# A two-layer decoder step on one core: conditioning vectors accumulated by column sets in TensorE's four strips and block-transposed on VectorE, and one gate vector moved from the attention stage into the first MLP

## Chip, cores and metric

One core of a Trainium2 chip. The metric is the device time of one execution in microseconds (us), and the median over runs where several are given.

## What is computed

The reference is one inference step of a two-layer trunk (model width D = 2048) for a prompt of 256 tokens and 8 samples of 8 tokens, 320 tokens in all. Cut to what matters here:

```
def ada_modulate(c, w, b):                       # c: (rows, D), w: (D, 3 D)
    m = jax.nn.silu(c) @ w + b
    shift, scale, gate = jnp.split(m[:, None, :], 3, axis=-1)

for layer in range(2):
    shift, scale, gate = ada_modulate(c, ada_mix_w[layer], ada_mix_b[layer])
    h = rmsnorm(x, norm_mix[layer]) * (1 + scale) + shift
    y = even_mixer(h) if layer == 0 else odd_mixer(h)     # even: attention and RG-LRU
    x = x + gate * y
    shift, scale, gate = ada_modulate(c, ada_mlp_w[layer], ada_mlp_b[layer])
    h = rmsnorm(x, norm_mlp[layer]) * (1 + scale) + shift
    x = x + gate * (jnp.square(jax.nn.relu(h @ w1[layer])) @ w2[layer])
```

The four `ada` matrices (2048 x 6144, f32, 50 MB each) are multiplied by only nine vectors c: one of the prompt and eight of the samples. This conditioning work is what the change touches. All other matrices are multiplied by 320 tokens.

## The kernel before

**Layout and precision.** Activations lie transposed, features on partitions, 320 tokens in the free dimension. Weights come in chunks of 512 rows x 256 columns (512 KB) into `raw`; ScalarE writes the high part `w_hi`, VectorE the remainder `w_lo` (`split`), and TensorE does three products for each tile (hi*hi, hi*lo, lo*hi; 24 matmuls of 320 columns for a chunk). Four chunks fill a pair of output tiles (`pair`). `raw`, `w_hi`, `w_lo` have four slots each, so ScalarE and VectorE run up to four chunks ahead of TensorE. Each engine runs its own instruction list in the order in which the code writes it; semaphores join them. SP issues all weight loads in one queue, in order.

**Conditioning.** The nine vectors, silu applied and padded to 32 columns, are the stationary operand `cs[:, k, :]` (128 rows x 32 columns) for row tile k of 16. A group is 512 columns of an `ada` matrix. Tile k goes to strip k % 4 of the array, that is to 32 of the 128 PSUM partitions of the bank `acc`, so that after 16 tiles each strip holds the sum over its four tiles (`ada_tile_in`). Then ScalarE copies the bank to `ares` (`ada_out`), TensorE adds the four strips and transposes in one go with a constant matrix (`fold`, four matmuls with 9 columns), and VectorE adds the bias and writes `mod` (`ada_bias`). A matrix has 12 groups: shift is groups 0 to 3, scale 4 to 7, gate 8 to 11.

**Where it is done.** Matrices are numbered 0 (mix, layer 0), 1 (MLP, layer 0), 2 (mix, layer 1), 3 (MLP, layer 1).

- Matrix 0, groups 0 to 9: in the opening, before and among the first products.
- "Turns" (two `pair`s, eight chunks) of the input projection and of the first MLP each take one group in four bursts of 1 MB (`narrow`, one buffer; four matmuls a burst) and one fold: matrix 0 groups 10 and 11 and matrix 1 groups 0 to 3 in the input projection (six turns), then 20 groups in the first MLP, five of the eight turns of each of its four blocks (`turn_with_ada`).
- The attention stage, which uses no large weights, takes 12 groups from `wide_later` (eight slots of 512 KB, on the room of `w_hi` and `w_lo`): groups 4 to 7 of matrix 1 in the 17 rounds of query and key normalisation (the qk rounds), groups 8 to 11 (the gate) over the eight heads of prompt attention, and groups 0 to 3 of matrix 2 over the eight samples of sample attention.

**Order in prompt attention.** For head h TensorE does the scores of head h + 2, two chunks of `wide_later`, the transposes of the weights of h, two more chunks, the products with the values, and after every second head a fold. VectorE scales the scores into `p_s` (L1458), which has two buffers and so waits for the transposes of head h - 2, and normalises them (ends with L1480).

**Order in sample attention.** POOL loads the cache pages of sample b + 2 (keys once `s_keys(b)` has read the buffer, values once sample b is done). TensorE: scores, `s_keys(b + 1)`, weights, values, with four chunks of `wide_later` among them.

Of the kernel before, what the change touches and what calls it, by code (L numbers as in the profile page):

```python
# [30 lines left out]
WIDE = 8  # L31
FIRST = 7
NARROW = 4
GROUPS = 3 * D // GCOLS
# [104 lines left out]
def trunk_kernel(nc, A, O):  # L139
    with ExitStack() as ctx:  # L140
# [33 lines left out]
        wide_later = at("wide_later", RW, [P, WIDE, 2, GCOLS])  # L174
# [77 lines left out]
        acc = aux[:, 1, :]  # L252
        folded = mm[:, 2, 1, 448:448 + 4 * NC]

        def first_slot(n):

            n %= FIRST
            return wide_first[:, n] if n < FIRST - 2 else narrow[:, 2 * n - 2 * (FIRST - 2):2 * n - 2 * (FIRST - 2) + 2, :]

# [46 lines left out]
        ada_copied, fold_done, mod_ready = sems("ada_copied fold_done mod_ready")  # L306
# [50 lines left out]
        def _(sp):  # L357
# [22 lines left out]
            def ada_wide(a, g):  # L380

                for k in range(8):
                    slot = KW.off % WIDE
                    if not (isinstance(KW.now, int) and KW.now < WIDE):
                        sp.wait_ge(wide_used, KW.now - (WIDE - 1))
                    sp.dma_start(wide_later[:, slot], ada_slab(ADA[a], k, g * GCOLS)).then_inc(wide_in[slot], 16)
                    KW.up()
# [17 lines left out]

            def matrix(W, pairs, first=0):
                with looped(sp, first, pairs, {K: 4}) as j:
                    load_quad(slab(W, 0, j * COLS))
# [3 lines left out]
            def w_in_turns(first, last, a, g0, after):  # L412

                with looped(sp, first, last, {K: 8, KN: 4}) as j:
                    turn_with_ada(slab(W_IN, 0, j * (2 * COLS) + COLS), a, j + (g0 - first),
                                  slab(W_IN, 0, (j + 1) * (2 * COLS)))
                turn_with_ada(slab(W_IN, 0, last * (2 * COLS) + COLS), a, last + (g0 - first), after)
# [48 lines left out]
            def feed_with_ada(b, a, g0, after):  # L466

                W1, W2 = mlp_weights(0)
                with looped(sp, 0, 3, {K: 8, KN: 4}) as j:
                    turn_with_ada(slab(W1, 0, b * D + j * (2 * COLS) + COLS), a, g0 + j,  # L470
                                  slab(W1, 0, b * D + (j + 1) * (2 * COLS)))
                turn_with_ada(slab(W1, 0, b * D + 7 * COLS), a, g0 + 3, inward(W2, b, 0))
                turn_with_ada(inward(W2, b, 1), 2, b + 4, inward(W2, b, 2))
                with looped(sp, 3, KT // 2, {K: 4}) as j:
                    load_quad(inward(W2, b, j))
# [4 lines left out]
            feed_with_ada(0, 2, 8, D)  # L480
            with looped(sp, 1, BLOCKS - 1, {K: 64, KN: 20}) as b:
                feed_with_ada(b, 3, b * 4 - 4, (b + 1) * D)
            feed_with_ada(3, 3, 8, None)
# [75 lines left out]
        def _(act):  # L559
            K, G, U, AG, AF, AW, AN = Tally(), Tally(), Tally(), Tally(), Tally(), Tally(), Tally()  # L560
# [17 lines left out]
            def ada_out(wide=False, opening=False):  # L578
# [3 lines left out]
                elif wide:  # L582
                    act.wait_ge(wide_used, AW.up(8))
# [125 lines left out]
            def turns_with_ada(n):  # L709

                with looped(act, 0, n, {K: 8, AG: 1, AN: 4}):
                    split(6)
                    ada_out()
                    split(2)

            def mlp(last, groups=0):
# [8 lines left out]
                def block_(ahead):  # L725
                    if groups:
# [1420 lines left out]
```

## Time and profile before

| | |
|---|---|
| median of 3 runs | 3193.6 us (3185.76 to 3196.08) |
| the profiled execution | 3191.07 us, its span 3189.3 us |
| TensorE busy | 3101.5 us, 97% of the span |
| VectorE busy, ScalarE busy | 46%, 35% |
| mean granted TensorE clock | 0.986 of full |
| data moved | 624.37 MB, mean 196 GB/s |
| input projection and opening | 0 to 421.7 us |
| qk rounds / prompt attention / sample attention | 421.7 to 478.5 / to 537.5 / to 621 us |
| output projection, first MLP | 629 to 767 us, 774 to 1790 us |
| odd mixer, second MLP | 1810 to 2257 us, 2271 to 3171 us |

Times of the trace count from the start of the span. Busy shares are of the whole span; a stage can be bound by something else than the engine that is busiest over all.

### The profile page before, as it was taken

How to read it: one execution, taken by the hardware profiler on the slowest of the kernel's cores; microseconds unless marked ns; L12 is line 12 of the kernel's file. 1: busy time of each engine (PE TensorE's matmuls, PEld its weight loads, DVE VectorE, ACT ScalarE, POOL GpSimd, SP SyncE). 2: the span in 40 equal slices, each digit the busy share in tenths (PEclk: the TensorE clock that was granted, in tenths of full speed). 3: DMA queues.
4: the chain of work that ended last, by engine and by line, in shares of the span. 5: the costliest groups of instructions: out<-in, count | busy, mean ns of one | idle time of the engine just before them, and what ended most of it. 6: DMA issues, size and time to landing. Idle time of an engine off the chain costs nothing.

```text
span 3189.3 us, 54574 instructions
## 1 busy us (share of the span) xinstructions
PE 3101.5 (97%) x21299; PEld 2845.2 (89%) x21299; DVE 1476.2 (46%) x2075; ACT 1105.6 (35%) x1345; POOL 29.6 (1%) x55
## 2 busy tenths in 40 slices
PE   8999998999999999999999999999899999999998
PEld 4888854598899889889889899999899999999998
DVE  3556544356334334334335545555544444444443
ACT  3334343234332333333332433333433333333332
POOL 0000000100000000000000000000000000000000
PEclk9999998999999999999999999999999999999999
DMA  9987789745765774775775344444344444444443
GB/s 329 336 272 230 238 321 347 275 140 166 252 216 167 256 235 160 239 243 163 231 240 182 126 148 148 151 148 150 121 151 149 147 151 147 149 151 147 149 151 105
DMA packets 507991, 624.37 MB, mean 196 GB/s; under 512 B 17728, under 2 KB 403521, under 8 KB 507524
## 3 DMA queue, kind: packets, MB, share of 16 engines
q1 hardware_dynamic: 499840, 595.66, 57.4%
q0 software_dynamic: 6112, 22.84, 1.9%
q10 hardware_dynamic: 1926, 4.24, 0.4%
q8 instruction: 86, 1.41, 0.2%
q14 instruction: 27, 0.22, 0.0%
HBM read 617.13 MB, written 5.54 MB: 195 GB/s over the span
## 4 chain that ended last, share of the span: by engine, by line
PE 93%; DVE 2%; DMA 2%; issue 2%; ACT 1%; POOL 0%; POOLq 0%; SPq 0%; ACTq 0%; DVEq 0%
PE mm L1652 86%; PE aux L1652 6%; DMA wide_later<-in_ada_mlp_w 1%; PE mm L1785 1%; DMA wide_first<-in_ada_mix_w 1%; DVE tmp L1046 0%; DMA kpage<-in_cache_k 0%; DVE h_lo L1072 0%; PE aux L2009 0%; DVE tmp L1062 0%; DVE tmp L1065 0%; DVE p_s L1458 0%; DVE w_lo L978 0%; ACT ares L588 0%; DVE p_s L1480 0%
## 5 line engine op out<-in xcount | busy, mean ns | idle before, releaser
L978 DVE TENSOR_TENSOR w_lo<-raw,w_hi 128x1024 fp32r<-128x1024 f32 x752 | 919.5, 1225 | 1345.8 <-ACT w_hi L571 1344.3
L571 ACT ACTIVATE w_hi<-raw 128x1024 fp32r<-128x1024 f32 x752 | 795.0, 1058 | 1704.9 <-PE mm L1652 1704.9
L1652 PE MATMUL mm<-h_hi,w_hi 128*128 128x320 f32 x3712 | 1168.7, 315 | 25.7 <-DVE h_lo L1072 18.2
L1652 PE MATMUL mm<-h_hi,w_lo 128*128 128x320 f32 x3712 | 1152.3, 310 | 0.0
L1652 PE MATMUL mm<-h_lo,w_hi 128*128 128x320 f32 x3712 | 1152.0, 310 | 0.0
L1652 PEld LDWEIGHTS mm<-h_hi,w_hi 128*128 128x128 f32 x3712 | 701.6, 189 | 125.4 <-issue 93.6
L1652 PE MATMUL mm<-u_hi,w_hi 128*128 128x320 f32 x2304 | 714.0, 310 | 0.0
L1652 PE MATMUL mm<-u_hi,w_lo 128*128 128x320 f32 x2304 | 711.9, 309 | 0.0
L1652 PE MATMUL mm<-u_lo,w_hi 128*128 128x320 f32 x2304 | 711.9, 309 | 0.0
L1652 PEld LDWEIGHTS mm<-h_lo,w_hi 128*128 128x128 f32 x3712 | 702.4, 189 | 0.1
L1652 PEld LDWEIGHTS mm<-h_hi,w_lo 128*128 128x128 f32 x3712 | 701.7, 189 | 0.0
L1652 PEld LDWEIGHTS mm<-u_hi,w_hi 128*128 128x128 f32 x2304 | 432.4, 188 | 13.4 <-issue 13.4
L1652 PEld LDWEIGHTS mm<-u_lo,w_hi 128*128 128x128 f32 x2304 | 432.5, 188 | 0.0
L1652 PEld LDWEIGHTS mm<-u_hi,w_lo 128*128 128x128 f32 x2304 | 432.4, 188 | 0.0
L1652 PE MATMUL aux<-narrow,cs 128*32 128x512 f32 x920 | 129.7, 607 | 5.6 <-issue 5.6
L1297 DVE TENSOR_TENSOR u_lo<-mtmp,u_hi 128x640 f32 x64 | 52.8, 826 | 67.0 <-ACT u_hi L722 67.0
L722 ACT ACTIVATE u_hi<-mtmp 128x640 f32 x64 | 47.3, 739 | 98.5 <-DVE mtmp L1294 98.5
L1652 PE MATMUL aux<-wide_later,cs 128*32 128x512 f32 x384 | 76.7, 650 | 2.9 <-DMA wide_later<-in_ada_mlp_w 2.9
L1236 DVE SCALAR_TENSOR_TENSOR xT<-mm,mod,xT 128x256 f32 (+1 forms) x160 | 69.3, 475 | 0.0
L1652 PEld LDWEIGHTS mm<-const,ares 128*128 128x128 f32 x384 | 48.5, 194 | 14.0 <-issue 13.8
L1652 PE MATMUL mm<-const,ares 128*128 128x9 f32 x384 | 47.8, 252 | 8.6 <-ACT ares L588 8.2
L1294 DVE TENSOR_TENSOR mtmp<-mtmp 128x640 f32<-128x640 f32 x64 | 52.4, 819 | 0.0
(273 smaller groups left out, 1140.0 us busy)
## 6 DMA issues: line engine op xcount, KB each, us to landing
raw<-in_mlp_w SPq DMA_DIRECT2D x512, 512.0 KB, 3.6
narrow<-in_ada_mlp_w SPq DMA_DIRECT2D x64, 1024.0 KB, 5.2
raw<-in_w_in_odd SPq DMA_DIRECT2D x96, 512.0 KB, 3.6
raw<-in_w_in_even SPq DMA_DIRECT2D x80, 512.0 KB, 6.7
narrow<-in_ada_mix_w SPq DMA_DIRECT2D x40, 1024.0 KB, 5.2
wide_later<-in_ada_mlp_w SPq DMA_DIRECT2D x64, 512.0 KB, 8.7
wide_first<-in_ada_mix_w SPq DMA_DIRECT2D x58, 512.0 KB, 8.5
raw<-in_w_out_even SPq DMA_DIRECT2D x32, 512.0 KB, 3.4
```

The lines of the kernel that those rows point to most:

```text
L571: fn(w_hi[:, slot], raw[:, slot], ACT.Copy).then_inc(hi_ready, 1)
L722: fn(u_hi[:, bass.ds(j, 2), :], mtmp[:, r], ACT.Copy).then_inc(u_hi_ready, 1)
L978: v.tensor_tensor(w_lo[:, slot], raw[:, slot], w_hi[:, slot].bitcast(F32), ALU.subtract).then_inc(lo_ready, 1)
L1236: ins = v.scalar_tensor_tensor(x, mm[:, r, m, 0:SEQ], g, x, ALU.mult, ALU.add)
L1294: v.tensor_tensor(mtmp[:, r], mtmp[:, r], mtmp[:, r], ALU.mult).then_inc(u_val, 1)
L1297: v.tensor_tensor(u_lo[:, bass.ds(j, 2), :], mtmp[:, r], u_hi[:, bass.ds(j, 2), :].bitcast(F32), ALU.subtract).then_inc(u_ready, 1)
L1652: return nc.tensor.matmul(out, lhsT, rhs, start=first, stop=last)
L1785: return nc.tensor.transpose(out, in_, const[0:rows, 0:rows])
```

## The change

1. **Column sets.** A part is a third of a matrix (shift, scale or gate: 2048 columns, what four groups were). Row tile k of a part is one load of 128 rows x 2048 columns (1 MB, 8 KB for each partition, where it was 2 KB pieces). It meets the same `cs[:, k, :]` four times, once in each strip, and strip s takes the columns t * 128 + s * 32 + i (t of 16, i of 32): runs of 32 values at a step of 128. All 16 row tiles accumulate in the same bank, so a part needs one bank and no sum over strips. Number and shape of the matmuls stay (64 for a part, 32 x 512).
2. **Block transpose.** VectorE transposes the bank in blocks of 32 x 32 into `ares`, which puts every value on the partition where `mod` wants it, and one instruction scales, adds the bias and writes 144 values a partition. ScalarE's copy and TensorE's fold are gone from all groups but the first 12.
3. **Gate of matrix 1** moves from prompt attention, which now has no conditioning work, to block 0 of the first MLP. The MLP's blocks take parts (1, gate), (2, scale), (3, shift), (3, scale) in the four turns of their first half, and the gates of matrices 2 and 3, a quarter of each in every block, in the first two turns of the second half, in two banks of their own that accumulate over the four blocks. That is six turns of a block with bursts, where it was five.
4. TensorE's loop over the four blocks of the first MLP is written out.
5. `wide_later` has four slots of 1 MB.

```diff
-WIDE = 8
+WIDE = 4
+        acc_gate, acc_last = mm[:, 2, 1, :], mm[:, 2, 0, :]
-        MOD_READY = [8, 24, 48, 48]
+        MOD_READY = [8, 14, 21, 21]
...
+        def ada_rows(W, row, part):
+            return W[bass.ds(row, P), bass.ds(part * D, D)]
...
-            ada_wide(1, 4)
-            with looped(sp, 5, GROUPS, {KW: 8}) as g:
-                ada_wide(1, g)
-            with looped(sp, 0, 4, {KW: 8}) as g:
-                ada_wide(2, g)
+            ada_wide(1, 1)
+            ada_wide(2, 0)
...
+            feed_with_ada(0, 1, 2, D)
+            feed_with_ada(1, 2, 1, 2 * D)
+            feed_with_ada(2, 3, 0, 3 * D)
+            feed_with_ada(3, 3, 1, None)
...
+            def ada_part(a, part, bank, *done):      # VectorE
+                dve.wait_ge(*done)
+                dve.wait_ge(mod_ready, AG.now)
+                AG.up()
+                AT.up()
+                v.transpose(ares[:, :], bank).then_inc(ada_turned, 1)
+                dve.wait_ge(ada_turned, AT.now)
+                bias = vec[:, bass.ds(part * KT + ADA_B[a], KT)].unsqueeze(2).broadcast_to([P, KT, NC])
+                v.scalar_tensor_tensor(mod[:, a, bass.ds(part * KT, KT), :],
+                                       ares.rearrange("p (t c) -> p t c", c=32)[:, :, 0:NC], 0.5, bias, ALU.mult, ALU.add
+                                       ).then_inc(mod_ready, 1)
...
+                    if part is not None:             # VectorE, between the halves of a block
+                        NU.up(16)
+                        ada_part(*part, acc, narrow_used, NU.now)
...
+                if h == 0:                           # VectorE, prompt attention
+                    ada_part(1, 1, acc, wide_used, KT)
...
+            def part_tile(bank, k, row):             # TensorE
+                cols = row.rearrange("p (t s i) -> p s t i", s=4, i=32)
+                for n in range(4):
+                    strip = slice(32 * n, 32 * n + 32)
+                    ins = mul(bank[strip, :].rearrange("p (t i) -> p t i", i=32), cs[:, k, :], cols[:, n], k == 0, k == KT - 1)
+                return ins
...
-                ada(range(4 * r, 4 * r + 2))         # TensorE, p_values of prompt attention
-                ada(chunks[2:])
-                if r:
-                    fold()
...
+                for b in range(BLOCKS):              # TensorE, first MLP
+                    pe.wait_ge(ada_turned, b + 3)
+                    turn_with_part(h_hi, h_lo, acc, 0, h_inputs(count),
+                                   ((pair_free, G.now + 1), lambda: (pair_free, G.now + 2)), R)
```

TensorE in prompt attention, head 1 of the kernel before and what follows it. `mm<-pj` are the scores of head h + 2, `const,p_s` the transposes of the weights, `p_t,vtok` the products with the values, `const,ares` the fold:

```order
L1652 MATMUL mm<-pj 128x128
L1652 MATMUL mm<-pj 128x256
L1652 MATMUL mm<-pj 128x128
L1652 MATMUL mm<-pj 128x256
L1652 MATMUL aux<-wide_later,cs 32x512 x4
L1785 MATMUL mm<-const,p_s 128x128 x3
L1652 MATMUL aux<-wide_later,cs 32x512 x4
L1652 MATMUL aux<-p_t,vtok 128x128 x3
L1652 MATMUL mm<-const,ares 128x9 x4
```

The same engine and place now:

```order
L1660 MATMUL mm<-pj 128x128
L1660 MATMUL mm<-pj 128x256
L1660 MATMUL mm<-pj 128x128
L1660 MATMUL mm<-pj 128x256
L1813 MATMUL mm<-const,p_s 128x128 x3
L1660 MATMUL aux<-p_t,vtok 128x128 x3
```

The eight conditioning matmuls of a head and the fold of every second head are gone from between the scores and the values.

TensorE at the end of a block of the first MLP before: the last product, then two branches, the inner loop's and the loop's over the blocks, which goes back to the first burst of the block:

```order
L1652 MATMUL mm<-u_hi,w_lo 128x320
L129 REGISTER_ALU
L129 COMPARE_AND_BRANCH
L129 REGISTER_ALU
L129 COMPARE_AND_BRANCH
```

And now, where the first burst of the next block (`narrow`) follows in the list:

```order
L1660 MATMUL mm<-u_hi,w_lo 128x320
L129 REGISTER_ALU
L129 COMPARE_AND_BRANCH
L1660 MATMUL aux<-narrow,cs 32x512 x4
L1660 MATMUL mm<-h_hi,w_hi 128x320
```

The jump back over a whole block is gone; only the inner loop's branch is left.

VectorE at the start of prompt attention now: the scores of head 0, the transpose and the bias of part (1, scale), and the scores of head 1. Before, there was nothing between the two heads' scores:

```order
L1468 SCALAR_TENSOR_TENSOR p_s<-mm,const 128x768
L1471 TENSOR_REDUCE small<-p_s 128x2
L1472 TENSOR_REDUCE small<-p_s 128x2
L1031 STREAM_TRANSPOSE ares<-aux 128x512
L1034 SCALAR_TENSOR_TENSOR mod<-ares,vec 128x144
L1468 SCALAR_TENSOR_TENSOR p_s<-mm,const 128x768
```

These two instructions are all that VectorE has for a part; before, each of its four groups had one addition of 36 values (L1033).

## Rows read from the trace of the kernel before

**Rows 1.** Page, part 1: busy time, share, instructions.

```profile
PE 3101.5 (97%) x21299; PEld 2845.2 (89%) x21299; DVE 1476.2 (46%) x2075; ACT 1105.6 (35%) x1345; POOL 29.6 (1%) x55
```

**Rows 2.** Windows view: stretch, length, busy of each engine, clock, DMA share, GB/s.

```profile
421.70:478.50 56.80, 50.72 (x272) 22.91 (x272) 30.74 (x69) 31.09 (x84) 2.54 (x4) 0.96 1.03 378
478.50:537.50 59.00, 48.24 (x295) 22.87 (x296) 29.10 (x84) 23.50 (x84) 4.27 (x8) 0.81 1.00 368
550.00:600.00 50.00, 48.02 (x602) 27.46 (x598) 19.93 (x72) 9.36 (x17) 10.53 (x20) 1.00 1.01 380
1281.00:1440.00 159.00, 159.00 (x1092) 140.10 (x1088) 60.32 (x64) 52.24 (x57) 0.00 (x0) 1.00 0.77 250
```

**Rows 3.** Chain, first MLP: start, length, work and instructions of each piece.

```profile
829.18 8.12 PE mm L1652 x56
...
838.29 7.23 PE mm L1652 x48
845.52 1.00 PE aux L1652 x8
```

**Rows 4.** Chain, second MLP.

```profile
2271.51 899.40 PE mm L1652 x6120
```

**Rows 5.** Waits of PE, 780 to 1780 us: total, times, longest.

```profile
PE aux L1652 <- issue: 5.6, 3, 2.0
```

**Rows 6.** Timeline of PE in the qk rounds: start, length.

```profile
445.06 1.06 PE L1652 MATMUL aux<-wide_later,cs 128*32 128x512 f32 x8
...
447.66 1.07 PE L1652 MATMUL aux<-wide_later,cs 128*32 128x512 f32 x8
...
449.56 1.03 PE L1652 MATMUL mm<-const,ares 128*128 128x9 f32 x8
...
451.16 1.07 PE L1652 MATMUL aux<-wide_later,cs 128*32 128x512 f32 x8
```

**Rows 7.** Timeline of DVE in prompt attention; brackets: idle before.

```profile
482.15 0.95 DVE L1458 SCALAR_TENSOR_TENSOR p_s<-mm,const 128x768 f32<-128x768 f32 x1
...
487.04 0.96 DVE L1458 SCALAR_TENSOR_TENSOR p_s<-mm,const 128x768 f32<-128x768 f32 x1 [1.07 <-PE mm L1785]
...
511.59 0.95 DVE L1458 SCALAR_TENSOR_TENSOR p_s<-mm,const 128x768 f32<-128x768 f32 x1
...
516.02 0.96 DVE L1458 SCALAR_TENSOR_TENSOR p_s<-mm,const 128x768 f32<-128x768 f32 x1 [0.72 <-PE mm L1785]
...
529.42 0.75 DVE L1480 SCALAR_TENSOR_TENSOR p_s<-p_s,small 128x128 f32<-128x128 f32 x2
```

**Rows 8.** Timeline of PE: transposes of the first sample's keys.

```profile
537.62 1.94 PE L1785 MATMUL mm<-const,kpage 128*128 128x128 f32 x16
```

**Rows 9.** Timeline of DVE, one scaling of scores a sample; last row chain.

```profile
552.17 0.42 DVE L1516 TENSOR_SCALAR s_s<-mm 128x256 f32<-128x256 f32 x1 [4.37 <-PE mm L1652]
561.33 0.42 DVE L1516 TENSOR_SCALAR s_s<-mm 128x256 f32<-128x256 f32 x1 [4.23 <-PE mm L1652]
...
613.17 0.42 DVE L1516 TENSOR_SCALAR s_s<-mm 128x256 f32<-128x256 f32 x1 [4.23 <-PE mm L1652]
...
621.05 1.01 PE aux L1652 x4
```

**Rows 10.** Page, part 6: DMA issues, size, median us from issue to landing.

```profile
narrow<-in_ada_mlp_w SPq DMA_DIRECT2D x64, 1024.0 KB, 5.2
...
kpage<-in_cache_k POOLq DMA_DIRECT2D x16, 512.0 KB, 8.7
```

**Rows 11.** Single operations near those that are new.

```profile
L588 ACT ACTIVATE ares<-aux x48: 575/599/600, 33.7 to 1696.9; 128x512 f32<-128x512 f32 x48
L1543 DVE TENSOR_TENSOR s_kT<-aux,small x1: 693/693/693, 624.3 to 624.3; 128x512 f32<-128x512 f32 x1
L1652 PE MATMUL mm<-xl_s,wgate 128*128 128x64 f32 x16 | 2.6, 245 | 0.0
L1652 PE MATMUL mm<-const,s_s 128*128 128x64 f32 x32 | 5.3, 287 | 1.9 <-DVE s_s L1527 1.9
```

More of the change, by code:

```diff
@@ L378, in ada_first, with ada_wide @@
                              ).then_inc(first_in[slot], 16)
[L380 to L384, printed above, removed]
+            def ada_wide(a, part):
+                for n in range(KT):
+                    slot = KW.now % WIDE
+                    if KW.now >= WIDE:
                         sp.wait_ge(wide_used, KW.now - (WIDE - 1))
-                    sp.dma_start(wide_later[:, slot], ada_slab(ADA[a], k, g * GCOLS)).then_inc(wide_in[slot], 16)
+                    sp.dma_start(wide_later[:, slot], ada_rows(ADA[a], P * n, part)).then_inc(wide_in[slot], 16)
                     KW.up()
@@ L404, in turn_with_ada, with turn_with_part @@
                         load(src)
+            def turn_with_part(src1, a, part, row, after):
+                sources = [src1(s) for s in range(SLOTS)]
+                if after is not None:
+                    sources += [after(s) for s in range(SLOTS)]
+                for n in range(4):
+                    sp.wait_ge(narrow_used, KN.now)
+                    sp.dma_start(narrow_row, ada_rows(ADA[a], row + P * n, part)).then_inc(narrow_in, 16)
+                    KN.up()
+                    for src in sources[2 * n:2 * n + 2]:
+                        load(src)
             def matrix(W, pairs, first=0):
@@ L707, in rounds, with mlp @@
                     split()
[L709 to L716, printed above, removed]
+            def mlp(last):
                 def hidden(r, j, ahead=4):
@@ L1282, in turn_with_ada @@
                 split(3)
[L1283 removed]
+                if late is not None:
+                    late()
                 split(1)
@@ L1287, in turn_with_ada, with mlp @@
                     f()
-            def mlp(n, last, groups=0):
+            def mlp(n, last, parts=False):
                 def hidden(r, j):
@@ L1733, in fold, with turn_with_part, burst @@
                 ins.then_inc(fold_done, 1)
+            def turn_with_part(hi, lo, bank, first, inputs=None, free=(None, None), count=G, after=None):
+                def burst(first):
+                    return lambda s: ada_part(bank, first + s // 2) if s % 2 == 0 else None
+                pair(0, hi, lo, inputs, free[0], count, before=burst(first))
+                pair(1, hi, lo, None, free[1]() if free[1] else None, count, before=burst(first + 2), between=after)
             def turn_with_ada(hi, lo, inputs=None, free=(None, None), count=G, after=None):
@@ L1934, in p_values @@
                 ins.then_inc(p_wT, 1)
-                chunks = range(4 * r, 4 * r + 4)
-                ada(chunks[2:])
                 pe.wait_ge(p_pt, h + 1)
@@ L1985, in _ @@
                 ins.then_inc(s_score, 1)
-                if b and b % 2 == 0:
-                    fold()
-                chunks = range(4 * (b % 2), 4 * (b % 2) + 4)
-                ada(chunks[0:1])
                 if b + 1 < NB:
                     s_keys(b + 1)
-                ada(chunks[1:2])
+                ada_wide()
                 pe.wait_ge(s_w, b + 1)
@@ L2012, in _ @@
                 ins.then_inc(s_o, 1)
-                ada(chunks[3:4])
-            fold()
-            pe.wait_ge(mod_ready, F.now)
             pe.wait_ge(s_norm, 1)
@@ new lines, in mlp @@
+            def mlp(count):
+                with looped(pe, 0, BLOCKS, {K: 64, G: 8, R: 8, UB: 8}):
+                    pair(0, h_hi, h_lo, h_inputs(count), (pair_free, G.now + 1), R)
+                    pair(1, h_hi, h_lo, None, (pair_free, G.now + 2), R)
+                    with looped(pe, 1, 4, {K: 8, R: 2}):
+                        for r in range(2):
+                            pair(r, h_hi, h_lo, None, (relu_out, R.now - 1), R)
+                    u_inputs = u_block()
+                    pair(0, u_hi, u_lo, u_inputs, (relu_out, R.now - 1))
+                    pair(1, u_hi, u_lo, None, (relu_out, R.now))
```

237 lines of the change are left out of this document (105 added, 132 removed).

## The prediction, made before the changed kernel was run

> **What bounds the kernel now.** I read the page first: TensorE is busy 97% of the span [rows 1], VectorE and ScalarE less than half. That is an average, so I then went through the chain of waits stage by stage. In the first MLP it never leaves TensorE: a piece of 48 product matmuls takes 7.23 us, a burst of conditioning matmuls 1.00 us, and a piece that also holds a fold 8.12 us [rows 3]. VectorE is busy 60 of 159 us there [rows 2]. So in the MLP and in the input projection each burst and each fold is paid in full. The attention stage is different. The windows view shows the DMA share at 1.03, 1.00 and 1.01 in the qk rounds, in prompt attention and in most of sample attention, at 368 to 380 GB/s, with TensorE at 48 of 59 us in prompt attention [rows 2]. The reader is to see that there it is the weight stream, with the engines' latencies beside it, that sets the pace.
>
> **Prices.** A chunk of the second MLP, which has no conditioning, is 24 matmuls: 899.40 / 6120 x 24 = 3.53 us [rows 4]. In the first MLP two chunks and a burst take 7.23 + 1.00 = 8.23 us [rows 3]. A burst costs 8.23 - 7.06 = 1.17 us, and a fold 8.12 - 7.23 = 0.89 us.
>
> **First MLP, conditioning.** 4 blocks x 6 turns x 4 bursts = 96 bursts where there were 80: 16 x 1.17 = 18.7 us more. All 20 folds go: 20 x 0.89 = 17.8 us less. Net +0.9 us. I take the burst's price as unchanged: number, shape and strips are the same. What is new is the moving operand's pattern, runs of 32 values. The nearest row is a matmul whose moving operand has runs of 8 (`xl_s`): 245 ns for 64 columns, where one with contiguous columns takes 287 ns, waits included [rows 11]. So the lower bound is no extra. The upper bound is that four strips do not stream such patterns side by side; that is a rival below.
>
> **First MLP, loads.** A burst is still one load of 1 MB into one buffer, landing 5.2 us after issue [rows 10], and the buffer is free for the 7.23 us between bursts [rows 3]: about 2 us of cover. Pieces of 8 KB instead of 2 KB should not be slower. If landing took over 7.2 us, all that is over would be paid 96 times.
>
> **First MLP, VectorE.** The new pair of instructions comes once a block between the halves, and twice more in the last block. The trace has no block transpose. Its bounds are the copy of the same bank on ScalarE, 0.60 us, and a VectorE operation on 512 values from PSUM, 0.69 us [rows 11]; I take 0.7 us, then a handoff of about 0.1 and 0.3 for the 144 values: 1.1 us. Were it three times as slow, 3.3 us. Behind it on VectorE is `w_lo` of the next pair, whose chunks TensorE wants 4 slots = 14 us after they were free; VectorE needs 1.2 of every 3.5 us. Both cases are hidden: zero; without that cover it would be 6 x 1.1 = 6.6 us. The added wait on TensorE, for the transpose before each block, is over by then, as the transpose comes half a block, some 120 us, earlier. The VectorE page of the Trainium skill (VectorE: DVE Perf Modes, "The three transpose paths") gives 311 ns for 128 x 128 in bf16; four of these would make an estimate of 1.24 us, which is no row of this case, and by it the one exposed transpose below would cost 0.5 us more.
>
> **First MLP, loop.** At the start of blocks 1 to 3 TensorE stood still for 5.6 us in all, with nothing shown that it waited for [rows 5]. At any other burst the stop is within its price of 1.17 us, of which its own piece is 1.00, so about 0.2 us. The place is the jump back over a block, which is gone. I take 5.0 us saved; the bounds are 0 and 5.6, since the second MLP has the same jumps and runs without a gap [rows 4], so it is the jump together with the registers of the conditioning code.
>
> **Input projection.** Six turns, four of them now by parts: 4 folds x 0.89 = 3.6 us saved. Bursts stay.
>
> **qk rounds.** Same 16 MB, same matmuls. A round takes 2.60 us, one with a fold 3.50 (447.66 to 451.16) [rows 6]: four folds, 3.6 us, and one copy of 0.60 us at the end of ScalarE's chain. The DMA share is 1.03 already, so the stream may give only part of it; the first load is also twice as large. I take 3.5 (0 to 6).
>
> **Prompt attention.** The 16 MB and 64 matmuls of the gate leave. What must still move is 5.5 MB (keys out, pages of two samples) and 4 MB ahead for the next part: 9.7 MB, at 370 GB/s 26 us, less than the stage. So the latency of a head decides. When it didn't wait for conditioning, VectorE went from one head to the next in 4.43 us (511.59 to 516.02), and in 4.89 us in a stretch of low clock (482.15 to 487.04) [rows 7]. Seven such steps from 482.15 at 4.7 us (nearer to the slow one, as TensorE has less to do now), 2.0 us for the last head's weights, 1.1 for the transpose of part (1, scale) between the first heads: 518.2, where it was 530.2 (529.42 + 0.75) [rows 7]. From there to the first keys it took 7.4 us [rows 8], of which conditioning is some 4.6: two bursts of 1.0, a fold and its copy of 0.9 and 0.6, and the handoffs between them. New start of sample attention: 521.0 instead of 537.6: **16.6 us** saved (13 to 19).
>
> **Sample attention.** Same 16 MB over eight samples, same pages. From 552.17 to 613.17 a sample takes 10.2 us on average, the fastest 9.16 [rows 9]. DMA is full, so the removed folds (0.45 us a sample) show only in part; the stream starts with four slots full and nothing queued. I take 3 us (0 to 7). At its end the last burst (1.01 us) [rows 9] and ScalarE's copy (0.60) no longer stand before the normalisation: 1.5 us.
>
> **Sum.** -3.6 - 3.5 - 16.6 - 3 - 1.5 + 0.9 - 5.0 = -32.3 us on an execution of 3191.07: 3158.8. That execution lies 2.5 us under the median of the three runs, so I say 3160.
>
> **Rivals.**
>
> *Pages come later (3176).* What speaks against the change: in sample attention the pages of the keys already take 8.7 us to land [rows 10], and the keys of sample b + 3 are asked for when sample b is done and needed about 1.2 periods later, so a later landing lengthens the period almost in full. With pieces of 8 KB in front of them a page load may wait for one more 1 MB load, 1.05 MB / 380 GB/s = 2.8 us, in six samples: 16 us given back. For it speaks the share of 1.01 [rows 2]; against it, that the bytes queued ahead, 4 MB at most, are the same. The rule behind it stands in the Trainium skill (DMA: Bandwidth & Descriptors, "Queues, rings and completion order"): an engine changes between queues only after a whole packet of several descriptors. No run here shows that yet.
>
> *The stream is lighter and both other stages follow (3151).* If 8 KB pieces move faster, the qk rounds gain 6 and the samples run at their fastest 9.16 us: 1.0 x 7 = 7 us. 3159 - 2.5 - 4 and some of the start, about 3151.
>
> *Strips don't stream column sets side by side (slower).* 96 bursts in the MLP and 16 in the input projection lie on the path. At 0.29 us more for each the gain is gone; if two go at a time instead of four, 1.0 us more, it is 3159 + 112 = 3271, and a little in the attention stage. Against it the runs-of-8 row [rows 11]; for it, that no row shows four such streams at once.
>
> *The gap moves nothing (3186).* Head latency at low clock is longer than 4.9, the loop's gap stays, and sample attention waits for its stream as before: what is left is mainly 3.6 + 1.5 and a few us of prompt attention.
>
> **Chances.** Forecast 0.58 (its own range 3150 to 3170), pages 0.14, lighter stream 0.12, nothing moves 0.08, strips 0.08. For 8 in 10: from 3144, below the lighter stream, to 3184, which takes in the pages. Within 0.3% is within 9.6 us of 3193.6, about what a measurement can tell from no change. Faster 0.84, same 0.08, slower 0.08.
>
> **What the profile after would show.** Bursts at 1.00 us and 8.23 us apart in the MLP; no gap over 0.3 us at blocks 1 to 3; DVE L1468 every 4.4 to 4.9 us; the first sample's keys at about 521 - 3.6 - 3.5 = 514 us on the new clock; a DMA share well under 1 in prompt attention; samples 9.2 to 10.2 us apart; first MLP 4 us shorter. I would be wrong if a burst grew, if `narrow` landed after 7.2 us, if the transpose took several us where it is exposed, or if the pages landed over 10 us after issue.

## The result and the profile after

The changed kernel takes 3179.7 us (median of 7 runs), the kernel before 3192.3 beside it: ratio 0.9962, 95% interval 0.995 to 0.9975. It is faster by 12.5 us; I had said 32.

I cut both traces at the same events, in the kernel before and in the kernel after:

| stage, us | before | after | difference | forecast |
|---|---|---|---|---|
| start to the first row of the qk rounds | 421.71 | 420.52 | -1.2 | -3.6 |
| qk rounds, to the first `p_s` | 58.51 | 52.98 | -5.5 | -3.5 |
| prompt attention, to the first keys | 57.40 | 40.96 | -16.4 | -16.6 |
| sample attention | 83.43 | 93.41 | **+10.0** | -3 |
| from there to the first MLP | 139.28 | 136.95 | -2.3 | -1.5 |
| first MLP | 1031.22 | 1026.63 | -4.6 | -4.1 |
| mixer of layer 1 | 466.28 | 466.27 | 0 | 0 |
| second MLP | 914.44 | 924.41 | **+10.0** | 0 |
| span | 3189.3 | 3179.2 | -10.1 | -32.3 |

The first stage varies by some 2 us from run to run in its opening; its part with turns, from the end of their first burst to the end of the stage, went from 211.84 to 208.30 us, -3.5. All terms but two hold within 2.4 us. These two took 13 and 10 us more than forecast; 22 are missing in all.

The page of the kernel after, part 1: TensorE is busy 36 us less than before [rows 1], more than the span lost, so it now waits more.

```profile
PE 3065.4 (96%) x21011; PEld 2819.2 (89%) x21011; DVE 1481.2 (47%) x2057; ACT 1085.5 (34%) x1309; POOL 29.9 (1%) x55
```

The windows view of the kernel after, columns as in [rows 2]: qk rounds, prompt attention, fifty microseconds of sample attention, first MLP.

```profile
420.52:473.50 52.98, 44.96 (x253) 20.44 (x255) 30.37 (x65) 28.75 (x80) 2.55 (x4) 0.97 0.99 410
473.50:514.46 40.96, 25.55 (x129) 17.56 (x126) 29.84 (x83) 21.45 (x80) 4.39 (x8) 0.68 0.38 150
527.00:577.00 50.00, 36.89 (x509) 22.58 (x505) 15.74 (x56) 6.49 (x12) 8.55 (x16) 0.83 0.90 347
744.82:1771.45 1026.63, 1020.54 (x6920) 919.47 (x6920) 435.65 (x502) 328.68 (x344) 0.00 (x0) 1.00 0.68 229
```

In the qk rounds the stream carries 410 GB/s where it carried 378, and in prompt attention its share is 0.38. In sample attention the share is 0.90, no longer 1.01, and the clock 0.83 where it was 1.00: there the stream waits too. Why, the waits of TensorE from 505 to 625 us say (total, times, longest), and the timeline of its key transposes (idle before, in brackets):

```profile
PE mm L1813 <- DMA kpage<-in_cache_k: 17.0, 3, 7.4
```

```profile
529.28 1.96 PE L1813 MATMUL mm<-const,kpage 128*128 128x128 f32 x16
542.71 3.58 PE L1813 MATMUL mm<-const,kpage 128*128 128x128 f32 x16 [5.23 <-DMA kpage<-in_cache_k]
552.00 1.96 PE L1813 MATMUL mm<-const,kpage 128*128 128x128 f32 x16
567.59 3.67 PE L1813 MATMUL mm<-const,kpage 128*128 128x128 f32 x16 [7.38 <-DMA kpage<-in_cache_k]
577.98 1.97 PE L1813 MATMUL mm<-const,kpage 128*128 128x128 f32 x16
590.58 3.54 PE L1813 MATMUL mm<-const,kpage 128*128 128x128 f32 x16 [4.40 <-DMA kpage<-in_cache_k]
```

In the kernel before all eight groups of transposes take 1.94 to 1.97 us, the first like [rows 8], and the longest stop for keys there is 1.4 us. Now three samples wait 4.4 to 7.4 us, and behind each stop the same 16 transposes take about 3.6 us, as matmuls do at the lower of the two clock levels. The first group takes 3.7 us as well: in prompt attention TensorE now idles, and its mean clock there is 0.68. The scalings, the twins of [rows 9], show the same from VectorE:

```profile
529.41 0.42 DVE L1526 TENSOR_SCALAR s_s<-mm 128x256 f32<-128x256 f32 x1 [3.27 <-PE mm L1660]
...
537.55 0.42 DVE L1526 TENSOR_SCALAR s_s<-mm 128x256 f32<-128x256 f32 x1 [3.27 <-PE mm L1660]
...
552.14 0.43 DVE L1526 TENSOR_SCALAR s_s<-mm 128x256 f32<-128x256 f32 x1 [3.42 <-PE mm L1660]
...
560.28 0.42 DVE L1526 TENSOR_SCALAR s_s<-mm 128x256 f32<-128x256 f32 x1 [3.27 <-PE mm L1660]
...
578.12 0.42 DVE L1526 TENSOR_SCALAR s_s<-mm 128x256 f32<-128x256 f32 x1 [3.41 <-PE mm L1660]
```

A sample in time takes 8.1 us, faster than the fastest of before (9.16). Every second one takes 14 to 18. The stage as a whole took 81.8 to 84.0 us in the five executions whose code up to here is that of the kernel before, and 91.6 to 94.2 us in the five with that of the changed kernel, so the difference is not chance. Last, the chain in the first MLP, the twin of [rows 3], and in the second, the twin of [rows 4]:

```profile
829.23 7.23 PE mm L1660 x48
836.46 1.00 PE aux L1660 x8
837.46 7.23 PE mm L1660 x48
```

```profile
2251.41 223.52 PE mm L1660 x1512
2474.93 1.81 issue
2476.75 227.05 PE mm L1660 x1536
2703.79 2.08 issue
2705.88 227.04 PE mm L1660 x1536
2932.91 1.55 issue
2934.46 2.43 PE mm L1660 x15
2936.89 0.64 issue
2937.53 223.25 PE mm L1660 x1521
```

The first MLP has its bursts 8.23 us apart and no stop "issue", that is, none for which the profile shows nothing that was waited for (5.6 us in [rows 5]). The second MLP, whose code is the same as before, has four such stops, 6.1 us, three of them at the jump back over a block, and the two blocks behind the first two jumps take 227.0 us where 1536 matmuls at 899.40 / 6120 [rows 4] are 225.7: behind these two stops the granted clock is at the lower level for some matmuls, behind the other two it stays at the upper one.

### The profile page after: what moved, and what is told of

It reads as the page before. It is cut to its first block, busy times and chain, and to the rows that moved or that the text cites. A ratio compares the mean times of both kernels' runs of the same rounds, so it can differ in the third digit from the quotient of the medians.

```text
span 3179.2 us, 52897 instructions
## 1 busy us (share of the span) xinstructions
PE 3065.4 (96%) x21011; PEld 2819.2 (89%) x21011; DVE 1481.2 (47%) x2057; ACT 1085.5 (34%) x1309; POOL 29.9 (1%) x55
## 4 chain that ended last, share of the span: by engine, by line
PE 92%; DVE 3%; DMA 2%; issue 2%; ACT 1%; POOL 0%; SPq 0%; POOLq 0%; DVEq 0%; ACTq 0%
PE mm L1660 86%; PE aux L1660 5%; PE mm L1813 1%; DMA narrow<-in_ada_mix_w 1%; DMA wide_first<-in_ada_mix_w 1%; DMA wide_later<-in_ada_mlp_w 1%; DVE tmp L1047 0%; DMA kpage<-in_cache_k 0%; DVE h_lo L1073 0%; DVE p_s L1468 0%; PE aux L2029 0%; DVE tmp L1063 0%; DVE p_s L1490 0%; DVE tmp L1066 0%; DVE small L1472 0%
## 5 line engine op out<-in xcount | busy, mean ns | idle before, releaser
L1660 PE MATMUL aux<-narrow,cs 128*32 128x512 f32 x792 | 113.0, 608 | 2.1 <-DMA narrow<-in_ada_mix_w 2.1
L1660 PE MATMUL aux<-wide_first,cs 128*32 128x512 f32 x232 | 43.1, 665 | 5.3 <-DMA wide_first<-in_ada_mix_w 4.5
L728 ACT ACTIVATE mtmp<-mm 128x640 f32<-128x640 f32 x64 | 44.0, 687 | 0.0
L691 ACT ACTIVATE tmp<-tmp,mod,amp 128x256 f32<-128x256 f32 x64 | 34.0, 590 | 23.0 <-DVE amp L1054 14.6
```

What stands on the lines that cost most here:

```text
L691: ins = fn(out, out, ACT.Identity, scale=amp[:, k, 0:1], bias=mod[:, n, k, 0:1])
L728: fn(mtmp[:, r], mm[:, r, :, 0:T], ACT.Relu).then_inc(relu_out, 1)
L1660: return nc.tensor.matmul(out, lhsT, rhs, start=first, stop=last)
```

## The experiments

Two questions: what makes sample attention slower, and what makes the untouched second MLP slower. All medians of one group below stand beside runs of the kernel before on the same chip.

**The kernel before again.**

> The kernel before once more, unchanged, to see whether the second MLP of 899.4 us without a stop is a property of the program or of one execution. If stops at the jumps back over a block belong to the program's layout, this trace shows again three stops in the first MLP (5.6 us in all) and none in the second, which takes 899 to 900 us. If they come by chance from execution to execution, the second MLP shows some here, or the first shows none; its span then differs by 3 to 10 us from 3189.3.

It took 3190.0 us in one execution, beside a median of 3190.6. Sample attention 81.8 us, first MLP 1031.19, second MLP 914.44: the landmarks repeat to 0.1 us in the MLPs and to 2 or 3 in the attention stage. The three stops in its first MLP are there again, and its second again has none. So stops belong to the program and do not come by chance.

**The kernel before, the first MLP's blocks written out.**

```diff
-                with looped(pe, 0, BLOCKS, {K: 64, G: 8, R: 8, UB: 8, F: groups, KN: 4 * groups}):
+                for _ in blocks_of(groups):
```

`blocks_of` gives the four blocks written out for the first MLP and the loop as it was for the second.

> The kernel before with one part of the change alone: TensorE's loop over the blocks of the first MLP written out. If the stops follow the layout of TensorE's program, the three stops of the first MLP (5.6 us) go and the second MLP, whose code now lies elsewhere, takes 909 us as in the changed kernel, where it was 899.4: in all about +4 us on the kernel before, 0 to +5. If the 10 us of the second MLP have to do with the column sets or with chance, the second MLP stays at 899.4 and the whole is 5 us faster than before.

3204.8 us, ratio 1.0042 (1.0029 to 1.0056): slower. The first MLP gains 5.8 us (1025.38), as the loop's gap had promised. The second, unchanged, goes from 914.44 to 932.50, with two stops at each jump:

```profile
2490.63 1.99 issue
2492.61 1.41 PE mm L1652 x8
2494.02 1.67 issue
2495.69 225.91 PE mm L1652 x1528
```

That is 18 us where 10 had been expected, and 14 us on the whole where 0 to 5 had been: the second stop at each jump was not foreseen. So the stops come to the second MLP without any column sets or block transposes, by what stands ahead of it in TensorE's program.

**The changed kernel, the second MLP's blocks written out.**

```diff
-                with looped(pe, 0, BLOCKS, {K: 64, G: 8, R: 8, UB: 8}):
+                for _ in range(BLOCKS):
```

> The changed kernel with TensorE's loop over the blocks of the second MLP written out too. If its stops (1.8, 2.1 and 1.6 us) and the low clock after each are those of the jumps back, the second MLP takes 899 to 901 us where it was 909.4, and the kernel is 9 to 10 us faster than the changed one, about 3170. If they are of another kind (the fetching of new code, a late load), straight code keeps them or makes more of them: 3180 or above.

3169.4 us, ratio 0.9933 (0.992 to 0.9947). Second MLP 914.22 us, no stop: 10.2 of the missing microseconds are the jumps.

**The changed kernel, keys first.** GpSimd asks for pages in one queue. Here the keys of sample b + 1 are asked for before the values of sample b, whose buffer comes free only at the end of a sample.

```diff
+                if 2 <= b < NB - 1:
+                    ahead2 = read_pages(b + 1)
+                    keys_of(b + 1, ahead2)
                 if b >= 2:
                     pool.wait_ge(s_o, b - 1)
```

`keys_of` waits for the key buffer (`s_kTt`) and issues the two key loads; the two value loads follow the wait for `s_o`.

> The changed kernel, but POOL asks for the key pages of sample b + 1 ahead of the value pages of sample b, so that they no longer wait for the end of a sample; same transfers, same bytes. If sample attention is set by the chain end of a sample, issue of the values, issue of the keys, landing, transposes (two samples in 23.5 us), the long stops of 4.4 to 7.4 us at the keys go, TensorE's clock stays up, and from the first to the last sample it takes 62 to 72 us instead of 78.6 (521.4 to 600.0); 7 to 15 us faster than the changed kernel. If the stream of 1 MB rows holds the pages back, the pages land later than 11 us when asked for earlier, and the stage stays within 3 us of what it is.

3164.1 us, ratio 0.992 (0.9906 to 0.9933). Sample attention falls from 93.4 to 77.6 us, below the 83.4 of before. Two samples of eight are late, the rest 8.1 us apart. The windows view of the same fifty microseconds has the stream full again:

```profile
527.00:577.00 50.00, 44.94 (x642) 26.52 (x643) 19.63 (x70) 7.93 (x15) 9.46 (x18) 0.90 1.02 414
```

**The changed kernel, the gate not moved.** Column sets and block transpose stay, but the gate of matrix 1 is computed in prompt attention as before (one line of the SP program; TensorE, VectorE and ScalarE follow).

```diff
             ada_wide(1, 1)
+            ada_wide(1, 2)
             ada_wide(2, 0)
```

> The changed kernel with one part of the change undone: the gate of matrix 1 is computed in prompt attention again, as column sets with the block transpose, and the first MLP's block 0 has no bursts in its first half. Theory (the terms of the prediction hold one by one): the move saved 16.4 us in prompt attention and costs 16 bursts x 1.17 = 18.7 us in the first MLP, so prompt attention comes back to 54 to 57 us (folds gone), the first MLP falls from 1026.6 to about 1008, and the total is 3177, -3 us against the changed kernel. If sample attention became slower because the stream's state at its start changed (four slots full, nothing queued behind), its stage falls back from 93.4 to about 83 and the total is 3167. Rival (a burst costs only its own piece of 1.00, or less, or the block without bursts waits for something else): the first MLP falls by 16 or less and the total is 3180 or more. Second MLP: 914.4 or up to 932, as the position of its code moves.

3173.0 us, ratio 0.9934 (0.9918 to 0.9951): by the medians faster than the change as made (0.9962), though the two intervals meet at 0.995. The stages say it more sharply. Prompt attention takes 49.6 us against 41.0 (54 to 57 had been expected), the first MLP 1010.0 against 1026.6: a burst is worth 16.6 / 16 = 1.04 us. Prompt attention was at the stream's rate:

```profile
474.23:523.86 49.63, 35.68 (x256) 15.79 (x256) 30.88 (x85) 21.25 (x80) 4.29 (x8) 0.95 1.02 418
```

Sample attention stays slow, 89.7 us with stops of 5.6, 5.2 and 4.7 us: the stream's state at its start isn't the cause.

**The changed kernel, rows loaded in pieces of 2 KB.**

```diff
-                    sp.dma_start(wide_later[:, slot], ada_rows(ADA[a], P * n, part)).then_inc(wide_in[slot], 16)
+                    for q in range(4):
+                        sp.dma_start(wide_later[:, slot, 512 * q:512 * q + 512],
+                                     ADA[a][P * n:P * n + P, part * D + 512 * q:part * D + 512 * q + 512]
+                                     ).then_inc(wide_in[slot], 16)
```

> The changed kernel with each row tile of the attention stage's conditioning loaded by four DMAs of 512 columns, so by pieces of 2 KB, with the same bytes in the same buffers. Rival under test (8 KB pieces in front of a page load make it land later): pages land in 9 to 10 us, stops of TensorE at the keys shrink, sample attention falls from 93.4 to about 83 us, while the qk rounds give back their gain (53.0 to 56 us); total about 3173. Theory (the order of the key and value requests and the phase of the loop set it, not the size of the pieces): sample attention stays at 90 to 95 us, the qk rounds give back 2 to 3 us, total 3180 to 3184.

3175.9 us, ratio 0.9942 (0.9926 to 0.9959). Sample attention 85.7 us, the stops for keys 11.4 us in 4 where they were 17.0 in 3. The qk rounds give back 3.5 us:

```profile
421.90:478.45 56.55, 46.35 (x253) 20.68 (x255) 30.47 (x66) 28.68 (x80) 2.54 (x4) 0.94 1.02 375
```

So each side was right in part: pieces of 8 KB carry 410 GB/s and pieces of 2 KB 375, and with the larger ones the pages come later. The last key page of a late sample landed 8.5 to 9.8 us after the end of its request here, and 10.0 to 13.0 us in the changed kernel. That is half the story, since stops remain. The loads themselves are smaller here too (256 KB, not 1 MB), and no run separates the size of a load from that of its pieces.

**The kernel before, keys first.** The same edit as in the fourth run, on the kernel before.

> The kernel before with one edit, the key pages of a sample asked for ahead of the value pages of the sample before it. If the late keys are a weakness of both kernels, covered in the kernel before by its folds, it gains as much as the changed kernel did (sample attention 83.4 to 76 to 79, total 3185). If only the changed kernel's stream exposes them, sample attention stays at 82 to 84 us, because there the stream of weights sets the pace (DMA share 1.01), total 3189 to 3192.

3189.7 us (10 runs), ratio 0.9987 (0.9978 to 0.9997). The interval allows a gain of 1 to 7 us. Sample attention 81.4 us, just below the 81.8 to 84.0 of the five executions, and no stop for keys is left where there were two, 2.0 us. Removing them bought 3 us at most in this stage; in the changed kernel the same order bought 15.8.

**The changed kernel, a row burst ahead of the keys' transposes.** TensorE's order in a sample: `ada_wide()` now before `s_keys(b + 1)`.

> The changed kernel with one edit on TensorE: in a sample the first conditioning burst stands ahead of the next sample's key transposes, not behind them. If the key pages are what is late, a burst of 1.0 us now runs in the time of the wait, and at each of the three long stops about 1 us is won back: sample attention 90 to 91 us, total 3177. Rival (the rows of weights are what is late): the transposes now stand behind a row that isn't there, sample attention grows to 95 to 100 us. If both are in time except for the three stops, no change within 2 us.

3175.8 us, ratio 0.9945 (0.9929 to 0.9962). Sample attention 88.5 us, 3 to 6 us below the spread of the changed kernel; the three stops are 4.55, 4.69 and 3.83 us. A burst did run inside the wait, and no row was late: what is late is the pages.

**TensorE's code moved, both kernels.** Repeated waits on a semaphore that is already up, two of them an instruction, stand ahead of the last normalisation, 176 in the changed kernel and 336 in the kernel before. They make the mixer ahead longer, by 7.2 and 15.9 us, once (2 to 12 had been expected for the latter), and change in the second MLP only where its loop lies. One execution of each.

```diff
+            for _ in range(176):
+                pe.wait_ge(l_row, 1)
             UB.off = 40
             norm()
```

> The changed kernel with 176 repeated waits on a semaphore that is already up, 88 instructions, put on TensorE's program between the output matrix and the last normalisation ahead of the second MLP. Nothing in the second MLP changes but where its loop over blocks stands: counted in instructions its start goes from 20855 to 20943, which in pieces of 256 (the instruction queue's packets are 16.4 KB, and 9640 more instructions on TensorE brought 0.64 MB more on it) is the same place within a piece, 207, as in the kernel before (11215). Theory (the stops come from where in a piece the start of the loop stands): the second MLP falls from 924.4 to 914.2 to 914.5 us. Rival (they come from how far in the program it stands, past 16 thousand instructions, or from anything in the state before it): it stays at 922 to 926 us. The waits themselves cost 1 to 8 us ahead of it, which says nothing.

> The kernel before with 336 such repeated waits, 168 instructions, at the same place: the loop of the second MLP starts at 11383, within a piece at 119, as in the changed kernel. Theory (place within a piece): the second MLP goes from 914.4 to about 924 us, with stops of TensorE of 1.5 to 2.1 us at each jump back over a block. Rival (distance, or anything the change did): it stays at 914.4 us. The waits themselves cost 2 to 12 us ahead of it.

The second MLP of the changed kernel falls to 915.00 us without a stop. That of the kernel before stays without one, 915.42. So moving the code removes the stops, but the second expectation failed: my count of the place was wrong, and its rival (distance in the program, or something else that the change did) was not yet ruled out. The view of the DMA queues, cut to blocks, shows what goes with them. Here are the changed kernel from 2475 to 2934 us, two blocks with two jumps, and the kernel before from 2495 to 2945 (queue, kind: packets, MB, share):

```profile
q1 hardware_dynamic: 67742, 67.28, 47.3%
q8 instruction: 18, 0.29, 0.3%
```

```profile
q1 hardware_dynamic: 67584, 67.12, 47.6%
```

Queue 8 brings code, in packets of 16.4 KB. In the kernel before six packets come in the first block and none at a jump; in the changed kernel seven come in the first block and nine in every later one, the first of them about 1 us ahead of the stop, two more within 7 us behind its start.

**The code moved by a worked-out number.** A piece is 256 instructions by my estimate (9640 more of TensorE's instructions came with 0.64 MB more on that queue, 66 bytes for each; the 27 packets that the first MLP of the kernel before fetches again, and the 27 of the second MLP of the changed one, stand in the two totals and cancel). The second stop lies where the loop's first piece ends: 15 matmuls, of two instructions each, behind the third jump in the chain above.

> The changed kernel with 80 repeated waits on a semaphore that is already up, 40 instructions, on TensorE ahead of the second MLP. Theory (count of pieces): TensorE's code arrives in pieces of 16.4 KB, 256 instructions. The loop over blocks is 1594 instructions, 6.2 pieces, so it lies in 7 pieces or, when it starts in the last 57 of one, in 8. In the changed kernel the second stop comes 15 matmuls, 30 instructions, behind the jump, so the loop starts 30 ahead of a border: 8 pieces, and seven or eight packets of code are fetched in every block. Moved by 40 it starts 10 behind a border: 7 pieces, nothing fetched after the first block, no stop, 914.4 to 915.5 us. Rival (any other place in the program, or the state before it): stops stay, 922 to 926.

> The same with 480 waits, 240 instructions: the loop starts 46 ahead of a border. Theory: 8 pieces again, packets in every block, stops at each jump back and a second one about 23 matmuls (3.5 us) behind it; 922 to 933 us. Rival (the more the code is moved back the better, or any wait ahead of the loop heals it): no stops, 914.4 to 915.5 us.

> The kernel before with 70 waits, 35 instructions, at the same place. By the times at which its packets of code come, its loop starts some 70 instructions ahead of a border (the changed kernel's packets come 3 us earlier in a block, 41 instructions at 13.6 a us), uncertain by 10: 7 pieces. Theory: moved by 35 it starts some 36 ahead, 8 pieces; the stops appear in a kernel that nothing of the change has touched, and its second MLP goes from 914.4 to 922 to 933 us. Rival (it is the changed program's length or state): it stays at 914.4 to 915.5 us.

One execution of each. All three came out in the time of the second MLP: 914.12 us with 7 packets in all; 923.07 with 34; and 924.05 with 34 in the kernel before, which had shown no stop here as long as the loop of its first MLP was a loop. The whole took 3171.9, 3203.5 and 3197.4 us beside 3194.5: the 240 instructions of the second run cost 23.6 us ahead of the MLP. Its chain, moved by 35 instructions:

```profile
2273.11 218.47 PE mm L1652 x1488
2491.59 2.14 issue
2493.73 227.05 PE mm L1652 x1536
2720.77 1.99 issue
2722.76 227.04 PE mm L1652 x1536
2949.81 1.57 issue
2951.38 3.31 PE mm L1652 x21
2954.69 0.31 issue
```

The second stop comes 21 matmuls, 42 instructions, behind the jump, where 36, uncertain by 10, had been worked out. Two details missed: the run moved by 240 has no second stop at its jumps, where one was expected 23 matmuls behind, and a later block fetches nine packets, not seven or eight.

**Three edits and two together.** First the changed kernel with the gate in prompt attention, keys first and the second MLP written out; then with the last two alone.

> The changed kernel with three edits together: the gate of matrix 1 computed in prompt attention, the key pages asked for ahead of the value pages, and the blocks of the second MLP written out. If the three are worth what each was alone against the changed kernel (-6.7, -15.6, -10.4 by the last medians) and do not overlap, 3147 us. If the first two overlap, since both shorten sample attention (89.7 and 77.6 us against 93.4), 3150. Sample attention 77 to 79 us, prompt attention 49.6, first MLP 1010, second MLP 914.2.

> The changed kernel with two edits, the key pages asked for ahead of the value pages and the blocks of the second MLP written out; the gate stays where the change put it. Against the run with three edits it gives the price of moving the gate alone, once the keys are no longer late. By the stages so far the move saves 8.7 us in prompt attention (49.6 to 41.0) and costs 16.6 us in the first MLP (1010.0 to 1026.6): this kernel takes 7.9 us longer than the other, about 3155. Rival (the prediction's prices, a gain of prompt attention of 16.6 against 16 bursts of 1.17): no difference beyond 2 us.

3148.1 us, ratio 0.9852 (0.9833 to 0.9871), and 3154.1, ratio 0.9879 (0.986 to 0.9898), both below either kernel. The difference, 6.0 us by the medians of four runs each, is the price of moving the gate; by the stages below it is 7.4 in prompt attention and the first MLP. Prompt attention 49.69 and 40.47 us, sample attention 81.15 and 80.54, first MLP 1010.02 and 1026.63, second MLP 914.42 in both. The larger saving of sample attention (77.6 us with keys first alone) did not repeat in full.

## Why the prediction was right or wrong

The direction was right, and so were most terms. The forecast failed in two steps.

**Failed: "Sample attention. I take 3 us (0 to 7)".** It is +10. I had read "DMA is full" and let the stream set the pace. Without folds and with faster pieces a sample takes 8.1 us, and then the round trip of the pages sets it: the values are asked for when a sample is done, the keys 2.2 us behind them, and the later of their two pages lands some 10 us after that; each of the two buffers is asked for once in two samples. The timeline of GpSimd has one such trip (idle before in brackets); the transposes that need these keys start at 542.71, above:

```profile
531.04 1.20 POOL L546 DMA_DIRECT2D kpage<-in_cache_k  x2 [1.17 <-PE mm L1813]
536.59 1.05 POOL L552 DMA_DIRECT2D vpage<-in_cache_v  x2 [4.35 <-PE aux L2029]
538.81 1.12 POOL L546 DMA_DIRECT2D kpage<-in_cache_k  x2 [1.17 <-issue]
551.18 1.05 POOL L552 DMA_DIRECT2D vpage<-in_cache_v  x2 [11.25 <-PE aux L2029]
```

From the end of the first request, 532.24, to 542.71 is 10.5 us, more than a sample of 8.1. From one request for values, 528.45, to the next for the same buffers, 551.18, two samples took 22.7 us: 3.8 us to the end of the keys' request, 10.5 to their landing, 3.6 of transposes, 4.9 to the end of the sample. The next such trip took 26.0. In the kernel before the same two trips (requests at 550.38, 571.51 and 591.14) took 21.1 and 19.6: it stood close to this limit already, so a row of samples of 8.1 us each was out of reach without another order of requests. I could have seen it. The 8.7 us of [rows 10] is a median over both pages of a sample; the view of `kpage` of the kernel before has the longest at 11.1, and the later page of a sample took 9.8 to 11.1 from its issue in five samples of eight. Its request for values at the end of the first trip, and the line of landings:

```profile
571.51 1.05 POOL L535 DMA_DIRECT2D vpage<-in_cache_v  x2 [8.63 <-PE aux L2009]
DMA to landing us min/median/max: 4.2/8.7/11.1
```

A long stop then costs twice: the wait, and 1.6 us for transposes at the low clock. *Pages come later* named this place, but not its cause: there it was 2.8 us a sample for a larger load in front. The runs give both parts. With the pieces made smaller the stage falls by 7.7 us, with the keys' order changed by 15.8, and in the kernel before the latter moves it by 3 us at most. The Trainium skill (DMA: Bandwidth & Descriptors, "Queues, rings and completion order") has an engine change queues only after a whole packet; the run with 2 KB pieces agrees in direction, 85.7 against 93.4 us, and no run here separates a packet from a load.

**Failed, or rather missing: the second MLP.** The sum had no term for a stage whose code is the same. It is +10. I had even noted that the second MLP has the same jumps and no gap, and took the gap of the first for "the jump together with the registers of the conditioning code". The runs show another cause: code that is loaded anew. For the second MLP they show it by moving the code alone; for the first MLP of before it is argued from the same pattern (34 packets, seven in its first block and nine in each later one; six in its second MLP, all in the first block) and from the stops' going when it was written out. The change, above all the first MLP written out, grew TensorE's program by some 9600 instructions and moved the loop of the second to where it lies in 8 pieces. Seven or eight is argued from the second stop and three runs that had been worked out ahead; how the chip holds pieces was not measured, and the first MLP's own loop was not tested in this way.

**Right, with these sizes.** Bursts stayed at 1.00 us and 8.23 apart, so the column sets stream in four strips as before. First MLP -4.6 for -4.1; its parts are -5.8 for the loop (forecast -5.0) and +1.3 for conditioning (+0.9), and a burst is worth 1.04, not 1.17. Prompt attention -16.4 for -16.6: heads 4.4 to 4.8 us apart. The first keys came at 514.46; 514 had been said. That this is so close is partly luck. From the scaling of head 1 (476.39) to the end of the last normalisation it took 33.6 us, where the sum had seven steps of 4.7 and 2.0, 34.9; from there to the keys it took 4.5, where 2.8 had been left:

```profile
509.22 0.75 DVE L1490 SCALAR_TENSOR_TENSOR p_s<-p_s,small 128x128 f32<-128x128 f32 x2
```

The block transpose is the one size that nothing in the trace had shown; the timeline of VectorE at the end of sample attention has it at 0.72 us, with the bias 0.31:

```profile
605.10 0.72 DVE L1031 STREAM_TRANSPOSE ares<-aux 128x512 f32<-128x512 f32 x1 [0.87 <-PE aux L1660]
605.86 0.31 DVE L1034 SCALAR_TENSOR_TENSOR mod<-ares,vec 128x144 f32<-128x144 f32 x1
```

I had taken 0.7 and 0.3. By the estimate from the Trainium skill (VectorE: DVE Perf Modes, "The three transpose paths") it would be 1.24 us, which is 0.52 more than the row shows. qk rounds -5.5 for -3.5: near what *The stream is lighter* had said (6); the run with 2 KB pieces gives the 8 KB pieces 3.5 of it. The other half of that rival, the samples, went the other way as a whole.

**What the sum hid.** It priced the two parts of the change together. The gate's move saves 8.7 us in prompt attention and costs 16.6 in the first MLP; the column sets and the transpose alone give 7.8 of the 16.4 us (57.4 to 49.6). The move loses 6 to 8 us. I had both prices, 18.7 for 16 bursts and a stage of 59 us at a DMA share of 1.00, and never asked what the stage takes with folds gone and the gate still there.

## What to carry to other kernels

- When a stage at a DMA share of 1 loses work, work out the next limit: the round trip from "buffer free" through the issuing queue to the landing, divided by the buffers. If it is longer than the new period, what was removed comes back as stops, and a long stop can lower the clock behind it. Ask for the operand that is needed first before one whose buffer comes free last.
- A change that makes an engine's program longer moves every loop behind it. Look at the stops "issue" and at the packets of the instruction queue in stages that were not touched, and price the parts of a change each by itself: work moved from a stage bound by the stream to one bound by TensorE is paid in full.

## What the runs showed of the hardware that I had not expected

- A jump back over a loop of 1594 instructions of TensorE is free (914.1 to 915.4 us for the second MLP, five kernels) or costs about 3 us each (922 to 925 us with three jumps): 1.5 to 2.1 us of stop, in some a second stop of 0.3 to 1.1 soon after, and in some the lower clock level behind one. Three kernels had six stops and no stretch at the lower level (922.8 to 923.9 us). 35 or 40 instructions ahead of the loop turn one into the other. In one kernel the two stops a jump cost 6 us (932.5).
- Code in a straight line costs nothing of the kind: 48 packets of it came in the first MLP of the changed kernel, with no stop.
- Loads of 1 MB from rows of 8 KB ran at 410 GB/s in the qk rounds, loads of 512 and 256 KB from pieces of 2 KB at 378 and 375.
